# Product-key search over 136 pair sums instead of 256, and expert steps moved between stretches

### Which function is being tuned?

```python
def block(xb):
    q = (xb @ q_w).astype(jnp.float32).reshape(-1, PEER_HEADS, 2, PEER_HALF)
    s = jnp.einsum('thkc,hknc->thkn', q, keys.astype(jnp.float32))
    s1, i1 = lax.top_k(s[:, :, 0], PEER_TOPK)
    s2, i2 = lax.top_k(s[:, :, 1], PEER_TOPK)
    nt = xb.shape[0]
    cand = (s1[..., :, None] + s2[..., None, :]).reshape(nt, PEER_HEADS, PEER_TOPK * PEER_TOPK)
    cidx = (i1[..., :, None] * PEER_NKEYS + i2[..., None, :]).reshape(nt, PEER_HEADS, PEER_TOPK * PEER_TOPK)
    top, pos = lax.top_k(cand, PEER_TOPK)
    idx = jnp.take_along_axis(cidx, pos, axis=-1)
    g = jax.nn.softmax(top, axis=-1).astype(xb.dtype)
    a = jax.nn.gelu(jnp.einsum('td,thkd->thk', xb, u[idx]))
    return jnp.einsum('thk,thkd->td', g * a, v[idx])
```

### What does the change do?

Pair sums are made only for row i = 0 with all 16 j, and for rows 1 to 15 with j from 0 to 7, which is 16 + 120 = 136 sums, by two instructions for four heads in place of one per head. The five search instructions of a head read 136 columns in place of 256. Three more small instructions per chunk turn a place in the 136 into i and j. The multiplication by the key numbers is one instruction per chunk and half in place of four. Four more expert steps stand before `gate_part(0)` and nine fewer before `gate_part(1)`; the places of some GELUs on ScalarE follow.

```diff
+CAND = TOPK + (TOPK - 1) * TOPK // 2
-EARLY_GELUS, LATE_GELUS = {10: 1, 24: 2, 31: 3}, {47: 6, 52: 7, 56: 8, 61: 9}
-GATE_GELUS = ({14: 4, 29: 5}, {8: 10, 21: 11})
+EARLY_GELUS, LATE_GELUS = {10: 1, 24: 2, 31: 3}, {46: 6, 51: 7, 55: 8, 61: 9}
+GATE_GELUS = ({10: 4, 25: 5}, {13: 10, 26: 11})
...
+                def sums(tile, half, lo, hi):
+                    a, b = top_v[:, 2 * lo:2 * hi:2, :], top_v[:, 2 * lo + 1:2 * hi:2, :]
+                    heads, low = hi - lo, TOPK // 2
+                    dst = pairs(tile, half).rearrange("p (h c) -> p h c", h=CHEADS)[:, lo:hi, 0:CAND]
+                    step(tt(dst[:, :, 0:TOPK], a[:, :, 0:1].to_broadcast([P, heads, TOPK]), b, ALU.add))
+                    step(tt(dst[:, :, TOPK:CAND].rearrange("p h (i j) -> p h i j", j=low),
+                            a[:, :, 1:TOPK].unsqueeze(3).to_broadcast([P, heads, TOPK - 1, low]),
+                            b[:, :, 0:low].unsqueeze(2).to_broadcast([P, heads, TOPK - 1, low]), ALU.add))
+                    dve.wait_ge(dve_step, n.own(dve_step))
+                def ranks(lo, hi):
+                    o = slice(lo * TOPK, hi * TOPK)
+                    flat_pos = pos[:, lo:hi, :].rearrange("p h k -> p (h k)")
+                    step(v_.tensor_scalar(part[:, 0, o], flat_pos, 3, None, ALU.logical_shift_right))
+                    step(v_.tensor_scalar(part[:, 1, o], flat_pos, 7, None, ALU.bitwise_and))
+                    dve.wait_ge(dve_step, n.own(dve_step))
+                    link(v_.tensor_copy(part_f[:, :, o], part[:, :, o]))
+                    link(v_.tensor_scalar(ids_f[:, 0, o], part_f[:, 0, o], 1.0, float(TOPK // 2), ALU.is_equal, ALU.mult))
+                    step(tt(part_f[:, 1, o], part_f[:, 1, o], ids_f[:, 0, o], ALU.add))
+                    step(v_.tensor_scalar(part_f[:, 0, o], part_f[:, 0, o], -1.0, 0.0, ALU.add, ALU.max))
+                    dve.wait_ge(dve_step, n.own(dve_step))
                 def candidates(tile, half):
                     link(v_.tensor_copy(top_f[:, :, :], top_i[:, :, :]))
-                    for h in range(CHEADS):
-                        step(tt(pair(tile, half, h).rearrange("p (i j) -> p i j", i=TOPK),
-                                bc(top_v[:, 2 * h, :], TOPK), rep(top_v[:, 2 * h + 1, :], TOPK), ALU.add))
-                    dve.wait_ge(dve_step, n.own(dve_step))
+                    sums(tile, half, 0, CHEADS)
                 def best_rows(tile, half, lo, hi):
                     for h in range(lo, hi):
-                        top16(best[:, h, :], pos[:, h, :], pair(tile, half, h))
+                        top16(best[:, h, :], pos[:, h, :], pair(tile, half, h)[:, 0:CAND])
...
                     if which == 0:
-                        link(v_.tensor_scalar(part[:, 0, :], flat, 4, None, ALU.logical_shift_right))
-                        link(v_.tensor_scalar(part[:, 1, :], flat, 15, None, ALU.bitwise_and))
-                        link(v_.tensor_copy(part_f[:, :, :], part[:, :, :]))
+                        ranks(0, CHEADS)
                     link(tt(pick, bc(part_f[:, which, :], TOPK), rep(iota[:, 0:TOPK], CSEL), ALU.is_equal))
-                    for h in range(CHEADS):
-                        sl = pick[:, h * TOPK:(h + 1) * TOPK, :]
-                        step(tt(sl, sl, rep(top_f[:, 2 * h + which, :], TOPK), ALU.mult))
-                    dve.wait_ge(dve_step, n.own(dve_step))
+                    by_head = pick.rearrange("p (h k) j -> p h k j", h=CHEADS)
+                    link(tt(by_head, by_head, top_f[:, which:CROWS:2, :].unsqueeze(2).to_broadcast(
+                        [P, CHEADS, TOPK, TOPK]), ALU.mult))
...
                 soft_out(*CHUNK_ORDER[5])
                 dve.sem_inc(tab_ready, n.post(tab_ready))
-                feed(10)
+                feed(14)
                 gate_part(0)
...
                 feed(8)
                 soft_out(*CHUNK_ORDER[7])
-                feed(24)
+                feed(15)
                 gate_part(1)
                 feed(60)
```

More of the change, by code:

```diff
@@ L1613, in best_rows @@
                     for h in range(lo, hi):
-                        top16(best[:, h, :], pos[:, h, :], pair(tile, half, h))
+                        top16(best[:, h, :], pos[:, h, :], pair(tile, half, h)[:, 0:CAND])
                 def indices(tile, half, which):
-                    flat = pos[:, :, :].rearrange("p h k -> p (h k)")
                     pick = pairs(tile, half).rearrange("p (s j) -> p s j", s=CSEL)
                     if which == 0:
-                        link(v_.tensor_scalar(part[:, 0, :], flat, 4, None, ALU.logical_shift_right))
-                        link(v_.tensor_scalar(part[:, 1, :], flat, 15, None, ALU.bitwise_and))
-                        link(v_.tensor_copy(part_f[:, :, :], part[:, :, :]))
+                        ranks(0, CHEADS)
@@ L1683, in first_head @@
                     link(v_.tensor_copy(top_f[:, 2 * h:2 * h + 2, :], top_i[:, 2 * h:2 * h + 2, :]))
-                    link(tt(pair(0, 0, h).rearrange("p (i j) -> p i j", i=TOPK), bc(top_v[:, 2 * h, :], TOPK),
-                            rep(top_v[:, 2 * h + 1, :], TOPK), ALU.add))
+                    sums(0, 0, h, h + 1)
                     best_rows(0, 0, h, h + 1)
@@ L1688, in first_head @@
                     pick = pair(0, 0, h).rearrange("p (s j) -> p s j", s=TOPK)
-                    link(v_.tensor_scalar(part[:, 0, o], pos[:, h, :], 4, None, ALU.logical_shift_right))
-                    link(v_.tensor_scalar(part[:, 1, o], pos[:, h, :], 15, None, ALU.bitwise_and))
-                    link(v_.tensor_copy(part_f[:, :, o], part[:, :, o]))
+                    ranks(h, h + 1)
                     for which in range(2):
```

### What does the profiler show before the change?

One profiled execution on the slowest core, in us unless ns is written; L12 is line 12 of the kernel. 1 busy time (PEld: TensorE's weight loads), 2 busy tenths in 40 slices (PEclk: granted clock), 3 DMA queues, 4 the chain that ended last, 5 costly groups with the idle time before them and its releaser, 6 DMA issues.

```text
span 3439.6 us, 36880 instructions
## 1 busy us (share of the span) xinstructions
PE 3191.1 (93%) x12568; PEld 2134.3 (62%) x12568; DVE 2697.7 (78%) x5061; ACT 955.6 (28%) x2074; POOL 1419.1 (41%) x1341
## 2 busy tenths in 40 slices
PE   7999999979999989999898897899989999899896
PEld 2555555544788878766664333688878866666342
DVE  2688888860799989997898656499989998799666
ACT  3243333430121137300462002121117500165000
POOL 1233333320123365447656652022354446655664
PEclk9999999989999989999999998999999999999998
DMA  5232222331558899999999996457899899999997
GB/s 219 74 104 98 101 101 99 119 119 74 210 185 304 298 380 326 352 375 392 387 353 380 409 408 233 161 201 268 297 357 329 318 383 381 409 349 354 409 409 306
DMA packets 246715, 948.74 MB, mean 276 GB/s; under 512 B 28288, under 2 KB 28416, under 8 KB 241280
## 3 DMA queue, kind: packets, MB, share of 16 engines
q0 software_dynamic: 147456, 536.94, 41.5%
q1 hardware_dynamic: 97056, 387.43, 30.3%
q10 hardware_dynamic: 2016, 22.02, 1.7%
HBM read 939.99 MB, written 6.29 MB: 275 GB/s over the span
## 4 chain that ended last, share of the span: by engine, by line
PE 62%; DVE 19%; DMA 11%; issue 5%; ACT 2%; POOL 1%; SPq 0%; DVEq 0%; ACTq 0%; POOLq 0%
PE psum L916 31%; PE psum L1211 18%; PE psum L1228 6%; DMA v_ring<-in_v,ids 4%; PE psum L1146 3%; DVE w_blk L1310 3%; DMA v_blk<-in_v 3%; DMA u_blk<-in_ut 2%; DVE y_acc L1313 2%; DVE mod_row L1724 2%; DVE w_blk L1313 2%; DVE cv_c L1313 1%; DVE w_blk L1405 1%; DMA mod_row<-in_u,ids 1%; PE psum L1022 1%
## 5 line engine op out<-in xcount | busy, mean ns | idle before, releaser
L551 POOL DMA_INDIRECT mod_row<-in_u,ids x512 | 624.3, 1219 | 1201.1 <-DVE dots L1724 804.1
L1211 PE MATMUL psum<-v_blk,w_blk 128*128 128x512 f32 x2048 | 932.6, 606 | 53.3 <-DMA v_blk<-in_v 46.8
L916 PE MATMUL psum<-h_d,u_blk 128*128 128x256 f32 x4096 | 931.3, 386 | 22.3 <-DMA u_blk<-in_ut 21.1
L916 PEld LDWEIGHTS psum<-h_d,u_blk 128*128 128x128 f32 x4096 | 787.3, 194 | 166.1 <-DMA u_blk<-in_ut 31.3
L1313 DVE SCALAR_TENSOR_TENSOR y_acc<-v_ring,wts,y_acc 128x1024 f32<-128x1024 f32 x508 | 653.5, 1286 | 167.4 <-DMA v_ring<-in_v,ids 161.3
L1724 DVE CUSTOM_DVE_ANT_0 mod_row<-mod_row,h_row 128x1024 f32<-128x1024 f32 x512 | 624.8, 1223 | 117.7 <-DMA mod_row<-in_u,ids 112.9
L1211 PEld LDWEIGHTS psum<-v_blk,w_blk 128*128 128x128 f32 x2048 | 384.6, 193 | 512.9 <-issue 399.2
L559 POOL DMA_INDIRECT v_ring<-in_v,ids x512 | 584.9, 1142 | 263.9 <-issue 146.7
L916 PE MATMUL psum<-h_t,w_blk 128*128 128x512 f32 (+3 forms) x1184 | 445.7, 534 | 5.2 <-ACT h_t L635 5.2
L837 ACT ACTIVATE o<-iota,tab_t 128x128 f32<-128x128 f32 x1024 | 313.0, 388 | 209.7 <-PE psum L1228 209.7
L916 PEld LDWEIGHTS psum<-h_t,w_blk 128*128 128x128 f32 (+1 forms) x1184 | 225.3, 193 | 198.4 <-issue 187.4
(11 more groups left out here) (228 smaller groups left out, 2968.7 us busy)
## 6 DMA issues: line engine op xcount, KB each, us to landing
u_blk<-in_ut SPq DMA_DIRECT2D x256, 512.0 KB, 6.2
v_blk<-in_v SPq DMA_DIRECT2D x256, 512.0 KB, 6.8
w_blk<-in_mod_wt SPq DMA_DIRECT2D x80, 512.0 KB, 3.3
w_blk<-in_q_w SPq DMA_DIRECT2D x12, 2048.0 KB, 8.8
w_blk<-in_xbc_w ACTq DMA_DIRECT2D x7, 2048.0 KB, 9.4
w_blk<-in_mod_w SPq DMA_DIRECT2D x4, 2048.0 KB, 18.3
w_blk<-in_out_w SPq DMA_DIRECT2D x4, 2048.0 KB, 7.8
mod_row<-in_u,ids POOLq DMA_INDIRECT x512, 7.7
```

The lines of the kernel that those rows point to most:

```text
L551: pool.indirect_dma_start(u_buf[k % RING], None, a["u"], bass.IndirectOffsetOnAxis(ids[:, i:i + 1], 0)).then_inc(u_full[k % RING], 16)
L916: ins = mm(dst, lhs(j), rhs(j), start=(j == 0), stop=(j == k - 1))
L1211: ins = mm(psum[:, 4 + 2 * t + h, :], w_blk[:, V_SLOTS[i], t * P:(t + 1) * P], v_blk[:, k % DRING, h * 512:(h + 1) * 512], start=(i == 0), ...
```

### How long did it take before?

| | before |
|---|---|
| time, median of 3 runs | 3438.15 us (3428.98 to 3439.87) |
| the profiled execution | 3441.38 us, span 3439.6 us |
| TensorE (PE) busy | 3191.1 us, 93% |
| VectorE (DVE) busy | 2697.7 us, 78% |
| ScalarE (ACT) busy | 955.6 us, 28% |
| GpSimd (POOL) busy | 1419.1 us, 41% |
| DMA | 948.74 MB, mean 276 GB/s |
| chain of waits, by engine | PE 62%, DVE 19%, DMA 11%, issue 5% |

### Faster or slower?

New time over old: 1.0054, so slower.

The kernel became slower. The change takes 3454.48 us (median of 8 runs, 3447.66 to 3457.93), the kernel before 3435.86 us (8 runs); the ratio is 1.0054, with a 95% interval of 1.0042 to 1.0065, so about 18.6 us more.

What follows compares the result with a forecast made beforehand. In the expert network TensorE, VectorE and DMA limits were taken to lie close together. Search savings, less added steps and longer tails, gave 0 to 4 us per layer; with a few for fuller transfers, 3430 us (3410 to 3451).

Steps and rivals of the forecast that it cites:

- The saving on VectorE: In the search: 2.9 us less VectorE work per chunk, about 16 us by gate part 0 and 22 us per layer.
- How early VectorE comes to part 0: Before gate part 0: four added steps of 3.5 to 4 us use nearly all 16 us saved; start 0 to 4 us earlier.
- The nine steps before part 1: Before gate part 1: VectorE comes over 30 us earlier, but only TensorE's waits of 12.79 and 10.57 us are gained.
- The tail: After part 1's last gates: five more steps of 1.05 MB at 391 GB/s cost 13 us more per layer.
- The bonus of a few microseconds for fuller transfers around the gate parts: Around the gate parts: fuller transfers where the DMA now has some slack, a gain of a few us.
- The way to the other side: Part 0 delayed 5 us, freed transfer time before part 1 unused, tails pay 13 us: 3450 us; slower by over 0.3%: 0.21.

### Why was the prediction wrong?

It forecast 3430 us (3410 to 3451), more likely faster than slower; the kernel takes 3454.48 us, 18.6 us more than before.

The main cause of the measured outcome is that five expert steps per layer were taken from a stretch where they were nearly free and put into the tail, the stretch from the last gates of part 1 to the end of the expert steps, which the DMA bounds. With these five put back before gate part 1 (20 steps there in place of 15) the kernel took 3423.72 us, 30.8 us less than the change, and its two tails were 18.8 and 18.0 us shorter. With all moved steps put back and only the search part kept it took 3407.21 us, 29 us less than the kernel before; with the moved steps alone on the old search it took 3466.56 us, 30 us more.

Point by point:

- **The saving on VectorE** was forecast at 22 us per layer. Right: VectorE's busy time fell by 47.1 us over the two layers, 23.5 us each.
- **How early VectorE comes to part 0** was forecast as 16 us saved less four steps of 3.5 to 4 us, and put at 0 to 4 us earlier. These terms give 0 to 2 us; the 4 has no source. The price of a step was right: from the kernel with the search part alone to two traces with the four steps, part 0 moved by 3.4 to 4.7 us for each step in the two layers (in layer one from 1244.17 to 1257.61 and 1260.91 us). A step has 2.6 us of arithmetic; the DMA moves 410 GB/s there. The saving was too high: with the search part alone VectorE came 14.1 us earlier in layer one and 10.0 us in layer two, counted from the first `u` block. It waited there 14.2 and 15.3 us for exponentials of ScalarE, where before it waited for none; the forecast had no term for this, and how much of the shortfall it explains was not separated. In the change part 0 thus started 2.6 us later than before in layer one and 4.1 us later in layer two, counted from the first `u` block, which is at the edge of the 3.3 us that lie between two traces of the same work.
- **The nine steps before part 1** were forecast to bring VectorE over 30 us forward and TensorE only by its wait of 12.79 and 10.57 us. Right in kind: VectorE came 31 us earlier in layer one and then stood still for 22.37 us. From where its part 0 ended to its first gates of part 1, TensorE took 256.2 us in place of 266.6 us in layer one, and 257.9 in place of 268.1 us in layer two.
- **The tail** was forecast to be 13 us longer per layer, from five steps of 1.05 MB at 391 GB/s. This is the term that was most mis-sized: the tail grew by 20.7 us in layer one and 16.6 us in layer two. In layer two the bytes do account for 13 us (104.4 MB in place of 99.1). The rest goes with the end: in the last 19.6 us, after the last `v` block, only gathers run, at 264 GB/s with VectorE busy 15.04 of 19.60 us, and the mean rate of the tail is 393 GB/s in place of 398. With 20 steps before part 1 the `v` blocks and the steps of layer two end within 0.9 us of each other. In layer one the tail moved 113.2 MB in place of 105.4: 5.3 MB more of gathers, and 2.6 MB more of direct loads. The last `v` blocks now fall wholly within it, and the loads for the next layer begin at 2095.30 us in place of 2105.23 us. At 401 GB/s the 7.8 MB are 19.6 of the 20.7 us. The early loads need not be lost: from the end of the steps to the first `u` block of layer two 219.5 us passed in place of 224.0.
- **The bonus of a few microseconds for fuller transfers around the gate parts** had the wrong sign. The two rings that hold fetched expert rows have five buffers each. When VectorE waits for TensorE, no buffer comes free and the gathers stop: none was issued for 24.19 us, and the DMA moved 302 GB/s in the 26.2 us before part 1, where the kernel before had moved 403 GB/s on average from 1560 us to its part 1. In part 1 it moved 338 GB/s, where it had moved 356. Transfer time was lost there, and the bytes stood in the tail.
- **The way to the other side** that it named, part 0 delayed by 5 us and unused transfer time before part 1 while each tail pays, is what happened in kind. It was priced at 3450 us, 12 us above the 3438.15 us that it started from; the medians lie 18.6 us apart. Its tails of 13 us were too short as well.

So three terms failed: the tail by 7.7 and 3.6 us, the start of part 0 by 3 to 7 us in layer one and 4 to 8 us in layer two, and the bonus. With its own numbers unrounded the forecast was already thin: 0 to 2 us at part 0, and 12.79 and 10.57 us against a tail of 13.4 us, make a change of -0.6 to +1.4 us gained in layer one and -2.8 to -0.8 us in layer two, so most of the 8 us below the kernel before rested on the bonus and on rounding.

Summed as the prediction summed, layer one comes to 9.2 us gained at the end of part 1 and 20.7 us lost in the tail; layer two to 10.4 us gained, counted from its first `u` block, and 16.6 us lost. That is 11.5 and 6.2 us lost. Of these 17.7 us, 4.5 were made up between the layers, which leaves the 13.2 us between the two profiled executions. The further 5.4 us between the medians are in neither trace, as the profiled execution before lies 5.5 us above its median.

The prediction also weighed only the sum of the whole change. Taken apart, there were two questions: what the search part saves, and what each moved step costs where it goes (3.5 to 4 us before part 0 by its own estimate) and frees where it leaves (nothing, once TensorE is last). The search part without any move was the better change.

The Trainium skill, page "DMA: Bandwidth & Descriptors", section "Where 436 GB/s comes from", puts the fabric's ceiling at 435 GB/s and says that for transfers between HBM and SBUF the HBM side binds, at about 358 GB/s for each core, which is half of what one stack gives. The traces of this kernel, which runs on one core, differ: from HBM to SBUF the kernel before moved 410 GB/s from 1225 to 1260 us, and the change 409 GB/s over the 86.9 us before its part 1. So the measured 410 GB/s is what to plan with in this kernel.

### What carries over to other kernels?

When work is spread by hand between stretches, price each unit of it where it goes and where it leaves. A step that takes 2.6 us of arithmetic cost 3.4 to 4.7 us of VectorE's time where the DMA was full, almost nothing where its engine would otherwise have waited for another, and 3.6 to 3.8 us in a tail that the DMA bounds. In this kernel a stretch without slack in transfers paid for bytes, not for instructions. Take units out of a stretch only until the other engine is last: with 20 steps TensorE already was, and each further one taken out only left VectorE and the DMA idle. Where trace is compared with trace, see first how far two traces of the same work differ: here the start of part 0 moved by 3.3 us, which is nearly a step. A change that makes work cheaper and also moves work should be measured in its two halves: here one half gained 29 us and the other lost more than that.

### What did the runs show of the hardware?

- In a wait for another engine the loss is not only the waiting engine's. With five ring buffers for each of `u` and `v` the gathers went on for a while after VectorE stopped at 1652.9 us and then ran out: the core's DMA moved 410 GB/s from 1653 to 1659 us and 214 GB/s from there to 1675.2 us, with only the direct loads left.
- TensorE's clock was lower after the wait before the gates. In the change TensorE stood 8.80 us before the first gates of part 0, with a granted clock of 0.61 in that wait. Its first 16 gate matmuls then took 3.65 us, in the kernel with the search part alone, with no wait just before them, 1.90 us, which is close to the ratio of its two levels, 1.2 and 2.4 GHz. In the first 15 us of part 0 the granted clock was 0.77 in the change and 1.00 with the search part alone. The Trainium skill, page "TensorE: Matmul & The Clock Gate", section "What's actually happening", says that TensorE's default state is the throttled one and that activity releases it; by that rule, the traces agree.
- Part 0 was longer where the clock was lower. From the first to the last gate of part 0, layer one took 154.5 us in the change and 149.1 us with the search part alone, layer two 156.7 and 146.3 us, at granted clocks of 0.94 and 0.98, and 0.93 and 1.00. Length times granted clock is 145 to 146 us in all four, so the 5 to 10 us per layer come out as clock. That the gap before the gates brought it is not shown: the clock also fell again later in the part, and with the moved steps alone on the old search TensorE waited longer, 15.24 and 14.22 us, and part 0 took 155.3 and 153.2 us.
- Removing a wait that the trace shows on the slow engine's path can give nothing. With four expert steps put into the wait for the exponential just before part 0, its 8.5 us turned into 6.4 us more of waits for gathers, and the time stayed within 0.2 us of the change.
